# Context norm and embedding scaling moved into the last expert round; first two projections of the second block in two column halves

## The edit

The buffers of the third and fourth expert pair are exchanged. In the last expert round VectorE scales the context (`NSC`) before the hidden product and the embedding (`PL`) after it, and ScalarE and VectorE make the context's high and low parts between the round's own steps. The gate stage loses these operations, and the third gate chunk is split ahead of its norm. `B0k0` and `B0k1` are computed in two column halves: the context half of `B0k0` ahead of the sum of the norm `B0n1`, that of `B0k1` behind the sum, and the token halves of both as the feature tiles are normed.

```diff
-        PL = cut(0, KD, S)
+        PL, NSC = cut(12288, KD, S), cut(14336, KD, S)
...
         def base_pair(m):
-            return (A[:, 10240:16384], ring[:, :, :].rearrange("p a n -> p (a n)"), SCR[:, :], HXW[:, 0:6 * CHUNK]
+            return (A[:, 10240:16384], ring[:, :, :].rearrange("p a n -> p (a n)"), HXW[:, 0:6 * CHUNK], SCR[:, :]
                     )[m % (NW // 2)]
...
+            def context_half(tile):
+                bank, W = open_tile(tile), split_weights()
+                opened.append((bank, W))
+                pe.wait_ge(ctx_split, KD)
+                for k in range(KD):
+                    product(bank[:, S:2 * S], [part[:, k, :] for part in W], (HH[:, k, S:2 * S], HL[:, k, S:2 * S]), k,
+                            k == 0, k == KD - 1, True)
+            def other_half(tiles):
+                for k in range(KD):
+                    pe.wait_ge(normed, waits.pop(0))
+                    for bank, w in opened:
+                        mm = product(bank[:, 0:S], [part[:, k, :] for part in w], (HH[:, k, 0:S], HL[:, k, 0:S]), k,
+                                     False, k == KD - 1, True)
+                        if k == KD - 1:
+                            mm.then_inc(tile_ready, 1)
...
-                norm_tail(f"{L}n1", ns(512 if l else S), 512 if l else S)
...
+                    halves = [f"{L}k{j}" for j in range(FIRST)]
+                    context_half(halves[0])
+                    norm_tail(f"{L}n1", ns(S), S)
+                    context_half(halves[1])
+                    h_ready(1)
...
-                fm3_first([f"{L}k{j}" for j in range(FIRST)], 512)
+                if l:
+                    fm3_first([f"{L}k{j}" for j in range(FIRST)], 512)
+                else:
+                    other_half(halves)
... ScalarE
+            def context_high(k0):
+                for k in range(k0, k0 + KD // 2):
+                    act.wait_ge(ctx_scaled, k + 1)
+                    act.activation(HH[:, k, S:2 * S], NSC[:, k, :], ACT.Identity, bias=MOD[:, 0, k, 1:2]
+                                   ).then_inc(ctx_high, 1)
...
                 act.activation(HID[:, b % 2, :], GU[:, 0:S], ACT.Silu).then_inc(silu_done, 1)
+                if nxt == ROUNDS:
+                    context_high(0)
                 act.wait_ge(hid_turned, b + 1)
                 act.activation(HIDT[:, b % 2, :], GU[:, 0:S], ACT.Copy).then_inc(hid_copied, 1)
+                if nxt == ROUNDS:
+                    context_high(KD // 2)
...
             split("n_pleg", first + 2)
+            split("pleg0")
...
-                if j >= 2:
-                    norm_square(j - 2, lambda k: X[:, k, 0:S], lambda k: NS[:, k, 0:S], lambda k: f"pleg{k}")
-                act.wait_ge(ctx_scaled, j + 1)
-                act.activation(HH[:, j, S:2 * S], NS[:, j, S:2 * S], ACT.Identity, bias=MOD[:, 0, j, 1:2]
-                               ).then_inc(ctx_high, 1)
+                if j:
+                    norm_square(j - 1, lambda k: X[:, k, 0:S], lambda k: NS[:, k, 0:S], lambda k: f"pleg{k}")
... VectorE
+            def embedding_scale():
+                for k in range(KD):
+                    dve.scalar_tensor_tensor(out=PL[:, k, :], in0=PLT[k // 2][:, k % 2 * S:k % 2 * S + S],
+                                             scalar=vec("ple_g", k), in1=R[:, 1, 0:S], op0=ALU.mult, op1=ALU.mult
+                                             ).then_inc(ple_scaled, 1)
+            def context_rest(k0, k1):
+                dve.wait_ge(ctx_scaled, KD)
+                for k in range(k0, k1):
+                    dve.wait_ge(ctx_high, k + 1)
+                    dve.scalar_tensor_tensor(out=HL[:, k, S:2 * S], in0=NSC[:, k, :], scalar=MOD[:, 0, k, 1:2],
+                                             in1=HH[:, k, S:2 * S], op0=ALU.add, op1=ALU.subtract).then_inc(ctx_split, 1)
...
             for b in range(ROUNDS):
+                if b == ROUNDS - 1:
+                    dve.wait_ge(ple_root, 2)
+                    for k in range(KD):
+                        dve.scalar_tensor_tensor(out=NSC[:, k, :], in0=X[:, k, S:2 * S], scalar=MA[:, 0, 1, k:k + 1],
+                                                 in1=R[:, 1, S:2 * S], op0=ALU.mult, op1=ALU.mult
+                                                 ).then_inc(ctx_scaled, 1)
                 dve.wait_ge(silu_done, b + 1)
...
+                if b == ROUNDS - 1:
+                    embedding_scale()
+                    context_rest(0, 4)
                 y_rest(b, 0)
+                if b == ROUNDS - 1:
+                    context_rest(4, 6)
                 y_rest(b, 1)
+                if b == ROUNDS - 1:
+                    context_rest(6, 8)
...
             split("n_pleg", c["chunk"] + 2)
+            split("pleg0")
             c["squares"] += KD
             norm_split(S, lambda st, k: vec("pleg_g", k))
-            dve.wait_ge(ple_root, 2)
-            for k in range(KD):
-                dve.scalar_tensor_tensor(out=PL[:, k, :], ...)
...
             for j in range(KD):
                 split(f"pleg{j}")
-                dve.scalar_tensor_tensor(out=NS[:, j, S:2 * S], in0=X[:, j, S:2 * S], scalar=MA[:, 0, 1, j:j + 1],
-                                         in1=R[:, 1, S:2 * S], op0=ALU.mult, op1=ALU.mult).then_inc(ctx_scaled, 1)
-                if j:
-                    context_rest(j - 1)
...
-                if j >= 4:
-                    add_square(j - 3, S, NS)
-            context_rest(KD - 1)
+                if j >= 2:
+                    add_square(j - 1, S, NS)
```

More of the change, by code:

```diff
@@ L468, in program @@
             sem("ple_root"), sem("combine_weights_ready"))
-        ctx_scaled, ctx_high = sem("context_scaled"), sem("context_high")
+        ctx_scaled, ctx_high, ctx_split, ple_scaled = (sem("context_scaled"), sem("context_high"), sem("context_split"),
+                                                       sem("embedding_scaled"))
         loaded_c, logits_copied = sem("loaded_c"), sem("logits_copied")
@@ L837, in split_weights, with product @@
                 return chunk_views(i)[1:]
-            def product(bank, w, x, k, start, stop):
+            def product(bank, w, x, k, start, stop, skip=False):
                 (wh, wl), (xh, xl) = w, x
-                pe.matmul(bank, wh, xh, start=start, stop=False)
-                pe.matmul(bank, wh, xl, start=False, stop=False)
-                return pe.matmul(bank, wl, xh, start=False, stop=stop)
+                pe.matmul(bank, wh, xh, start=start, stop=False, skip_group_check=skip)
+                pe.matmul(bank, wh, xl, start=False, stop=False, skip_group_check=skip)
+                return pe.matmul(bank, wl, xh, start=False, stop=stop, skip_group_check=skip)
             def fm3(tile, T, x=None):
@@ L865, in fm3_first @@
                                      k, k == 0, k == KD - 1)
+                        if k == KD - 1:
+                            mm.then_inc(tile_ready, 1)
+            opened = []
+            def context_half(tile):
[11 more added lines that the diff above has]
+                                     False, k == KD - 1, True)
                         if k == KD - 1:
@@ L1239, in _ @@
                     fm3(f"pleg{j}", S)
-                if j == 1:
-                    c["normed"] += KD
             for l in range(2):
@@ L1246, in _ @@
                 T = b["T"]
-                norm_tail(f"{L}n1", ns(512 if l else S), 512 if l else S)
-                if l == 0:
-                    c["normed"] += KD
-                h_ready(2 if l else 1)
+                if l:
+                    norm_tail(f"{L}n1", ns(512), 512)
+                    h_ready(2)
+                else:
[4 more added lines that the diff above has]
+                    h_ready(1)
                 items = norm_items(l)
@@ L1662, in _ @@
                 norm(f"{L}n1", KD, lambda k: X[:, k, 0:Tn], lambda k: NS[:, k, 0:Tn], Tn, 1.0 / D,
-                     lambda k: f"pleg{k}" if l == 0 else f"B0down{GROUPS_F - 1}_{k}", k0=0 if l else KD - 2)
+                     lambda k: f"pleg{k}" if l == 0 else f"B0down{GROUPS_F - 1}_{k}", k0=0 if l else KD - 1)
                 norm_high(Tn, lambda st, k: MOD[:, l, k, st:st + 1])
@@ L2235, in _ @@
             split("n_pleg", c["chunk"] + 2)
+            split("pleg0")
             c["squares"] += KD
             norm_split(S, lambda st, k: vec("pleg_g", k))
-            dve.wait_ge(ple_root, 2)
-            for k in range(KD):
[L2240 to L2249, removed]
+            dve.wait_ge(ple_scaled, KD)
             for j in range(KD):
                 split(f"pleg{j}")
-                dve.scalar_tensor_tensor(out=NS[:, j, S:2 * S], in0=X[:, j, S:2 * S], scalar=MA[:, 0, 1, j:j + 1],
-                                         in1=R[:, 1, S:2 * S], op0=ALU.mult, op1=ALU.mult).then_inc(ctx_scaled, 1)
-                if j:
-                    context_rest(j - 1)
                 dve.wait_ge(freed["act"], plan.freed[f"pleg{j}"][1])
@@ L2261, in _ @@
```

(8 more changed lines are left out.)

## The computation

```python
x = x + hierarchical_moe(rms_norm(x, ffn_norm_g[i]), ...)              # 32 experts
ple = rms_norm(p[i] @ w_ple[i], ple_norm_g[i])                         # embedding
x = x + jax.nn.sigmoid(rms_norm(x, ple_gate_norm_g[i]) @ w_ple_gate[i]) * ple
# second block, first layer
h  = modulate(rms_norm_2(x,   g_norm1[i]), sh1, sc1)                   # tokens
hc = modulate(rms_norm_2(ctx, g_norm1[i]), mc[0], mc[1])               # context
p  = h  @ w_in[i]                                                      # k, v, q, gates, ...
pc = hc @ w_in[i][:, :...]
```

## Baseline

| what | value |
|---|---|
| time, median of 3 runs | 2027.55 us (2023.39 to 2028.67) |
| the profiled execution's own time | 2028.5 us |
| its span in the profile | 2026.3 us |
| busy: PE / PE weight load / DVE / ACT | 94% / 74% / 58% / 45% |
| chain that ended last, by engine | PE 77%, DVE 9%, DMA 6%, ACT 5% |
| HBM read | 392.86 MB, 194 GB/s over the span |

### Its profile

One profiled execution on the slowest core, in us unless ns is written; L12 is line 12 of the kernel. 1 busy time (PEld: TensorE's weight loads), 2 busy tenths in 40 slices (PEclk: granted clock), 3 DMA queues, 4 the chain that ended last, 5 costly groups with the idle time before them and its releaser, 6 DMA issues.

```text
span 2026.3 us, 28951 instructions
## 1 busy us (share of the span) xinstructions
PE 1901.1 (94%) x11410; PEld 1507.2 (74%) x11410; DVE 1171.4 (58%) x2027; ACT 902.3 (45%) x1552; POOL 104.5 (5%) x156
## 2 busy tenths in 40 slices
PE   7989888898799999999998999999999899999999
PEld 7859854444677754588887888888777558998999
DVE  5657653232823356659885766666753456656665
ACT  5454322113553557742233532332274576445453
POOL 0000002221000000001000000001000000000000
PEclk9979899999899999999999999999999999999999
DMA  9616699999333100136553444555533012554553
GB/s 312 218 37 212 224 380 403 401 403 384 106 125 98 43 1 21 63 123 212 195 174 128 144 146 137 175 184 192 193 119 120 21 42 86 186 167 146 187 187 126
DMA packets 210822, 345.47 MB, mean 170 GB/s; under 512 B 13760, under 2 KB 158400, under 8 KB 209408
## 3 DMA queue, kind: packets, MB, share of 16 engines
q1 hardware_dynamic: 188592, 284.88, 40.5%
q0 software_dynamic: 21952, 57.97, 8.3%
q10 hardware_dynamic: 144, 0.79, 0.1%
HBM read 392.86 MB, written 1.05 MB: 194 GB/s over the span
## 4 chain that ended last, share of the span: by engine, by line
PE 77%; DVE 9%; DMA 6%; ACT 5%; issue 2%; SPq 0%; DVEq 0%; ACTq 0%
PE PS L842 19%; PE PS L844 19%; PE PS L843 19%; PE PS L949 3%; PE PS L1159 2%; PE PS L965 2%; DMA A<-in_w_exp 2%; DVE CR L1795 2%; PE PS L977 2%; ACT CR L1380 2%; PE PS L1142 1%; PE PS L955 1%; PE PS L1187 1%; DMA ring<-in_w_exp 1%; DMA HXW<-in_w_exp 1%
## 5 line engine op out<-in xcount | busy, mean ns | idle before, releaser
L1795 DVE TENSOR_TENSOR CR<-ring,CR 128x1024 fp32r<-128x1024 f32 x328 | 400.3, 1222 | 338.0 <-ACT CR L1380 328.2
L842 PE MATMUL PS<-HX,CR 128*128 128x256 f32 (+1 forms) x1496 | 506.2, 338 | 30.0 <-DVE HX L1844 14.6
L843 PE MATMUL PS<-HX,CR 128*128 128x256 f32 (+1 forms) x1496 | 495.9, 331 | 0.0
L844 PE MATMUL PS<-HX,CR 128*128 128x256 f32 (+1 forms) x1496 | 495.5, 331 | 0.0
L1380 ACT ACTIVATE CR<-ring 128x1024 fp32r<-128x1024 f32 x328 | 344.2, 1051 | 268.7 <-PE PS L844 267.1
L842 PEld LDWEIGHTS PS<-HX,CR 128*128 128x128 f32 x1496 | 289.5, 194 | 66.5 <-issue 40.1
L842 PE MATMUL PS<-AR,CR 128*128 128x256 f32 (+1 forms) x960 | 317.8, 331 | 8.5 <-DVE AR L1907 8.5
L843 PE MATMUL PS<-AR,CR 128*128 128x256 f32 (+1 forms) x960 | 316.9, 330 | 0.0
L844 PE MATMUL PS<-AR,CR 128*128 128x256 f32 (+1 forms) x960 | 316.9, 330 | 0.0
L843 PEld LDWEIGHTS PS<-HX,CR 128*128 128x128 f32 x1496 | 289.4, 193 | 29.3 <-issue 4.6
L844 PEld LDWEIGHTS PS<-HX,CR 128*128 128x128 f32 x1496 | 289.1, 193 | 25.3
(11 more groups left out here) (264 smaller groups left out, 2436.7 us busy)
## 6 DMA issues: line engine op xcount, KB each, us to landing
ring<-in_w_in SPq DMA_DIRECT2D x66, 1024.0 KB, 5.3
ring<-in_ffn_w SPq DMA_DIRECT2D x64, 1024.0 KB, 5.3
LC<-in_w_mod POOLq DMA_DIRECT2D x48, 512.0 KB, 4.0
BR<-in_w_mod POOLq DMA_DIRECT2D x48, 512.0 KB, 3.7
A<-in_w_exp SPq DMA_DIRECT2D x14, 1536.0 KB, 18.8
SCR<-in_w_exp SPq DMA_DIRECT2D x12, 1536.0 KB, 16.7
ring<-in_w_out SPq DMA_DIRECT2D x12, 1024.0 KB, 4.8
ring<-in_w_exp SPq DMA_DIRECT2D x8, 1536.0 KB, 18.1
```

Source lines behind the costliest of these rows:

```text
L842: pe.matmul(bank, wh, xh, start=start, stop=False)
L843: pe.matmul(bank, wh, xl, start=False, stop=False)
L844: return pe.matmul(bank, wl, xh, start=False, stop=stop)
L1795: dve.tensor_tensor(lo, src, hi, ALU.subtract).then_inc(lo_done, 1)
```

## Expected

The waits around TensorE were taken to set the end: VectorE, then the norm's chain of sums and root, then TensorE itself. The terms -2 -2 -4 -6 -1 +1 summed to -14 us, giving 2014 us, range 2008 to 2021.

## Measured

Run time went down by 0.74%.

| | before | with the change |
|---|---|---|
| median of 6 runs, us | 2028.09 (2023.39 to 2028.67) | 2012.60 (2009.55 to 2014.42) |
| ratio, 95% interval | | 0.9926 [0.9916, 0.9937] |
| span of the profiled execution, us | 2026.3 | 2012.5 |

The account below looks back on a forecast made before the run.

Parts of the forecast that it names:

- The gate stage gains 2 us: Gate stage: one context scaling and one subtraction fewer per tile, about 0.35 us gained a tile, 2 us over six tiles.
- Embedding scaling and the earlier third weight chunk gain 2 us more: Between norm and third gate tile: embedding scalings leave the path, weights split ahead; nets about 2 us after 1 us norm delay.
- The norm's sum: After the gate stage: sum starts some 3 us after the last gate matmul instead of 6.9 us, gaining 4 us.
- The two projections gain 6 us and the sum 1 us: Behind the norm: 48 matmuls of 256 columns, 5.8 us instead of 12.6 us, gain 6 us; sum at full clock, 1 us.
- The last expert round is delayed by 0.5 to 1 us: Last expert round: added scalings and splits mostly fit VectorE's 4 us gaps, leaving perhaps 0.5 to 1 us of delay.
- the rest of the kernel keeps the gain: After the first two projections: what follows is TensorE's own work and should keep the 14 us.
- The strongest way to slower: Expert rounds: exchanged buffers upset transfers, 2 us more in each of eleven rounds, +22 us, about 2036 us; slower 0.05.

## Afterwards

### Why the prediction was right

The main cause: with the context's high and low parts finished before the gate stage, TensorE computes the context halves of two projections, 48 matmuls, in waits in which it stood idle before. From the last gate matmul to the first finished projection the kernel took 24.3 us before and 12.5 us after; the gate stage itself fell from 36.5 to 32.3 us, counted from the last product of the expert rounds. Together that is 16.0 us in the trace, and 15.5 us in the time. In the traces the 16.0 us divide in this way: 3.9 us came already with the context work in the gate stage and the projections whole (embedding scaling, earlier third chunk and earlier squares, which no run took apart), 5.7 us with the context's move, compared at the same clock in the gate stage, and 6.4 us with the column halves.

Point by point, as the forecast had its terms:

- The gate stage gains 2 us as VectorE loses two operations a tile. Measured 1.9 us: 34.2 us with the context work in it and 32.3 us without, both at full clock.
- Embedding scaling and the earlier third weight chunk gain 2 us more, after 1 us by which the earlier split holds the norm back. Measured 2.4 us (36.5 us before, 34.2 us with the context work left in the gate stage), with the first gate matmul 0.6 us later and not 1 us. But this was so only where the first gate matmuls had the full clock, as in the profiled execution of the change; in one with half clock there (36.7 us) nothing was left. Before, the half clock cost nothing that the trace shows, since TensorE had to wait 1.38 us for the third tile's weights after it. So it is in part luck that this term came out. As times, the kernel with only these parts and the earlier squares took 2024.13 us, a ratio of 0.9988 [0.9975, 1.0001], and is not told from no change.
- The norm's sum (the matmuls that add up its squares) starts some 3 us after the last gate matmul instead of 6.9 us, worth 4 us. Measured 2.9 us, a gain of 4.0 us, with the first context half in front of it. Of this, 1.3 us comes without the context's move: with the context work left in the gate stage and both projections whole the sum started 5.6 us after the last gate matmul. There VectorE no longer adds squares behind its last context subtraction, a part of the diff that the forecast did not name.
- The two projections gain 6 us and the sum 1 us. Measured: 5.9 us from the first token matmul to the copy of the first projection, where it had been 12.6 us, thus 6.7 us, and the sum 0.9 us for 2.1 us, thus 1.2 us.
- The last expert round is delayed by 0.5 to 1 us, entered as 1 us. Measured 0.02 us; this is the term that was furthest off. The gains were together about 1 us larger than forecast. That the rest of the kernel keeps the gain held only in part: in the profiled pair 2.1 us of the 16.0 were lost again in later stages that the diff doesn't change. So the nearness of 14 us to 15.5 us is in part luck.
- The strongest way to slower, exchanged buffers that upset the expert transfers, didn't come: the last round's last product starts at 501.94 us before and at 501.96 us after.

The forecast's sum was right, but its form hid something that the runs showed: the terms are not separate savings. With the projections whole and the context work moved, the kernel took 2020.25 us; with the halves kept and the context work in the gate stage it took 2026.65 us, not told from before; with the context work in the gate stage and the projections whole 2024.13 us. In the traces the halves are worth 6.4 us beside the move and 1.8 us without it, and in the times 7.7 us beside it and nothing that can be told without it. For without the move VectorE's last context subtraction ends 5.9 us after the last gate matmul: TensorE's idle time lies before the work that should fill it, and the half then runs at a granted clock of 0.52, for 5.4 instead of 2.9 us, ahead of the sum. With both halves behind the sum this kernel took 2022.39 us, so the order seems to matter too; how much of the 3.9 us between the two (by their ratios to the kernel before) is the order is open, since the traces differ by 1.6 us only.

It was not the clock alone. With the halves run and thrown away, the clock stayed full through the wait and the kernel took 2019.22 us, 6.6 us above the change; in the trace the full clock gives 1.9 of the 6.4 us that the halves are worth, and the work taken from behind the norm 4.5 us. And it is not the halves alone: with both of them behind the sum, the change took 2015.92 us, and 3.4 us longer in the trace, because the wait ahead of the sum then stays empty and the clock behind it is half (0.50); the times don't tell it from the change.

### What to carry to other kernels

Before work is cut in parts to fill an engine's wait, ask when the inputs of the part that should go there are finished: the filling and the early inputs belong together, and the filling without the early inputs can be worth little or nothing (here 1.8 us in the trace, where it was 6.4 us with them). Idle stretches of a helper engine in a stage that is bound by something else (here VectorE in an expert round, 10 us of additional work at a cost of 0.02 us) are the place for such inputs. Price a part that is put ahead of a chain's next step by what the step already waits for: here a half of 2.9 us ahead of the sum cost about 1 us (2.9 instead of 2.0 us from the last gate matmul to the sum), and putting it behind cost 3.4 us in the trace. Where the inputs come late, as with the context work in the gate stage, the other order was the better one, by 1.6 us in the trace.

### What the runs showed of the hardware

The clock at the first gate matmuls differed between executions that had done the same. Ahead of them TensorE was idle for 3.3 us in each of the seven kernels with the embedding scaled early (in the change from 507.69 to 511.01 us, with the first two projections computed whole from 508.01 to 511.33 us; up to here these two are the same instructions). The windows, of the change and of the kernel with the projections whole:

```profile
511.00:513.00 2.00, 1.99 (x16) 2.00 (x17) 2.00 (x7) 1.08 (x3) 0.00 (x0) 1.00 0.76 264
```

```profile
511.30:513.30 2.00, 1.97 (x9) 2.00 (x10) 2.00 (x6) 1.06 (x4) 0.00 (x0) 0.50 0.83 287
```

Four of the seven kept the full clock over the same idle time and three fell to the lower level, which cost up to 2.5 us of the gate stage (34.8 against 32.3 us, 36.7 against 34.2 us). The Trainium skill's page "TensorE: Matmul & The Clock Gate", section "What's actually happening", says that the count of slow matmuls at a kernel's start varies between runs of one kernel; these traces show the like in the middle of a kernel, with 2.5 us beside it. A difference of 2 to 3 us between two single traces of such a kernel may be this and nothing else.
